# A rank for each chain of a static schedule, and a new order of the weight tiles

## The edit

The 28 weight tiles come in another order; each chain gets a rank of its own, numbered within its name in the order in which the chains are made (unit0 and unit1 are the two halves, unit2 and unit3 the block inverses of the head pairs; conv0 is gk0, conv1 gv0, and so on). Chains on one level share a rank.

```diff
-STREAM = [(tile[:-1], int(tile[-1])) for tile in """gk0 gv0 fk0 gk1 fq0 gq0 gv1 fv0 gq1 fq1 fq2 gq2 fq3 fk1 gk2 fv1 gv2 z0 z1 gk3 gv3 fk2 fv2 fk3 gq3 fv3 z2
-z3""".split()]
+STREAM = [(tile[:-1], int(tile[-1])) for tile in """gk0 gv0 fk0 gq1 fq0 gk1 gv1 fv0 gq0 fq2 fk1 fq1 fq3 gk2 fv1 gv2 gq2
+fk2 z1 gk3 z0 gv3 fv2 gq3 z2 fk3 fv3 z3""".split()]
...
-RANK = {n: i for i, n in enumerate("""conv gdnout xa x split woutf fv scan negs z att out gates tail norm fk fq attout q mem ff load unit
-load_x main parts acc""".split())}
+RANK = {n: i for i, level in enumerate("""conv7 ; conv1 ; conv4 ; fv1 attout0 ; parts0 ; gdnout0 ; conv5 ; conv2 ; unit2 ; conv6 ; fk3 unit3 ; ff0 ; scan0
+woutf0 ; out0 ; conv3 ; negs0 ; fv2 ; fv0 ; x0 ; acc0 q0 fk1 att0 z0 tail0 ; fk0 ; mem0 ; conv0 ; norm0 ; split0
+; xa0 fv3 unit0 unit1 ; load0 ; fk2 ; gates0 fq0 ; load_x0 ; main0""".split(";")) for n in level.split()}
 SLACK = 0.22
...
-    streams = []
+    streams, count = [], {}
 
     def stream(name, steps, chained):
-        streams.append([RANK[name], list(steps), chained, 0])
+        count[name] = count.get(name, -1) + 1
+        streams.append([RANK[name + str(count[name])], list(steps), chained, 0])
```

## What the kernel has to compute

```python
h = rms_norm(x, norm_mix_g)
fox_qkv, fox_f, gdn_qkv, gdn_b, gdn_a, gdn_z = split(h @ w_in)     # 3*512, 8, 3*512, 4, 4, 512
o_a = rms_norm(forgetting_attention(rms_norm(fq), rms_norm(fk), fv, fox_f + bias))     # 8 heads of 64
gqkv = silu(causal_depthwise_conv(gdn_qkv, conv_w))                                    # 4 taps
o_b = gated_delta_rule(l2_norm(gq), l2_norm(gk), gv, g, beta)                          # 4 heads of 128
o_b = rms_norm(o_b) * silu(gdn_z)
x = x + concat(o_a, o_b) @ w_out
x = x + cross_attention(rms_norm(x) @ w_cq, rms_norm(mem) @ w_ckv) @ w_co              # 4 heads of 128
x = x + square(relu(rms_norm(x) @ w_mlp1)) @ w_mlp2                                    # 4096 wide
```

## Where the time went without the edit

| | us |
|---|---|
| median of 3 runs (645.79 to 656.42) | 647.41 |
| profiled execution, its own time | 645.68 |
| its span, slowest core (630.3 to 643.5) | 643.5 |
| TensorE matmuls busy | 560.5 (87%) |
| VectorE busy | 380.9 (59%) |
| ScalarE busy | 252.4 (39%) |
| chain that ended last, share of TensorE | 77% |

### One profiled run, no edit

How to read it: one execution, slowest core, us unless ns; L and a number is a source line. 1 busy time by engine, 2 the same in 40 slices (tenths; PEclk the granted TensorE clock), 3 DMA queues, 4 the chain that set the end, 5 groups by cost and what they waited for, 6 DMA issues and landing times.

```text
span 643.5 us, 7367 instructions; the slowest of 8 cores (630.3 to 643.5 us)
## 1 busy us (share of the span) xinstructions
PE 560.5 (87%) x2782; PEld 429.0 (67%) x2790; DVE 380.9 (59%) x610; ACT 252.4 (39%) x467; POOL 27.4 (4%) x25
## 2 busy tenths in 40 slices
PE   2869985687999999799799999989896657999997
PEld 0538874466788987588577889865452243888885
DVE  5856889756655674657657645632212342688885
ACT  3246453523142141444432231332310342778873
POOL 3300007000000000000000000000000000000000
PEclk9979997988999999889799799989896968999999
DMA  7251120004010001201001000097304973599920
GB/s 226 94 173 66 34 98 25 9 33 165 0 34 2 2 33 35 65 34 66 2 33 34 34 33 2 8 324 289 131 0 154 326 304 114 208 327 327 361 101 33
DMA packets 9778, 69.72 MB, mean 108 GB/s; under 512 B 1136, under 2 KB 1392, under 8 KB 6800
## 3 DMA queue, kind: packets, MB, share of 16 engines
q1 hardware_dynamic: 9744, 69.26, 31.4%
HBM read 68.73 MB, written 0.52 MB: 108 GB/s over the span
## 4 chain that ended last, share of the span: by engine, by line
PE 77%; DVE 10%; DMA 6%; issue 3%; ACT 2%; POOL 1%; SPq 0%; DVEq 0%; ACTq 0%; POOLq 0%
PE ps L859 25%; PE ps L830 10%; PE ps L1148 7%; PE ps L1158 7%; PE ps L1063 5%; PE ps L824 4%; PE ps L1082 3%; PE ps L1050 3%; PE ps L1022 3%; DMA x_raw<-xt 2%; DMA block<-wblocks 2%; PE ps L1038 2%; PE ps L880 2%; PE ps L918 1%; PE ps L959 1%
## 5 line engine op out<-in xcount | busy, mean ns | idle before, releaser
L859 PE MATMUL ps<-x_hi,w_hi 128*128 128x512 f32 x256 | 109.1, 426 | 5.6 <-DVE w_lo L1643 4.7
L859 PE MATMUL ps<-x_hi,w_lo 128*128 128x512 f32 x256 | 102.9, 402 | 0.0
L859 PE MATMUL ps<-x_lo,w_hi 128*128 128x512 f32 x256 | 102.7, 401 | 0.0
L1919 DVE TENSOR_TENSOR part_lo<-block,part_hi 128x1024 fp32r<-128x1024 f32 x64 | 74.7, 1221 | 19.5 <-ACT part_hi L1452 19.5
L1452 ACT CAST part_hi<-block 128x1024 fp32r<-128x1024 f32 x64 | 62.9, 1045 | 7.0 <-PE ps L1148 3.7
L859 PEld LDWEIGHTS ps<-x_hi,w_hi 128*128 128x128 f32 x256 | 50.2, 196 | 15.9 <-DVE w_lo L1643 5.1
L859 PEld LDWEIGHTS ps<-x_hi,w_lo 128*128 128x128 f32 x256 | 49.7, 194 | 11.3
L859 PEld LDWEIGHTS ps<-x_lo,w_hi 128*128 128x128 f32 x256 | 50.0, 195 | 8.7 <-issue 0.2
L1063 PE MATMUL ps<-block,memT 128*128 128x512 f32 x64 | 32.2, 639 | 4.3 <-DMA block<-wblocks 2.3
L1369 ACT ACTIVATE probs<-ps,a_sc 128x1024 f32<-128x1024 f32 x8 | 8.9, 1116 | 51.2 <-DVE a_sc L1818 51.2
L1148 PE MATMUL ps<-part_hi,xg_hi 128*128 128x512 f32 x64 | 26.4, 413 | 2.4 <-DVE xg_lo L1880 2.4
(11 more groups left out here) (297 smaller groups left out, 1057.5 us busy)
## 6 DMA issues: line engine op xcount, KB each, us to landing
block<-wblocks SPq DMA_DIRECT2D x22, 2048.0 KB, 12.8
wraw<-wstream SPq DMA_DIRECT2D x28, 512.0 KB, 3.4
x_raw<-xt SPq DMA_DIRECT2D x8, 512.0 KB, 5.6
x_sq<-memtok SPq DMA_DIRECT2D x2, 512.0 KB, 5.1
memT<-memx SPq DMA_DIRECT2D x1, 1024.0 KB, 6.7
cst<-consts SPq DMA_DIRECT2D x1, 708.0 KB, 11.8
x_own<-x_mine SPq DMA_DIRECT2D x1, 512.0 KB, 18.9
out<-sq_t SPq DMA_DIRECT2D x2, 256.0 KB, 2.1
```

The costliest lines, as they stand in the source:

```text
L859: op = mm(bank(bank_of(last)), w[:, k, :], r[:, k, halves[h]], start=(k == 0 and a == 0), stop=(k == KT - 1 and a == 2))
L1919: tt_(part_lo[SLOT[B_FF + n // QUARTERS]][:, n % QUARTERS, :], raw_part(n), part_hi[:, n % HI_SLOTS, :].bitcast(F32), ALU.subtract).then_i ...
```

## Expected

The prediction took TensorE to bound the kernel, with the last 156 us a fixed chain. Its sum was 647.4 - 6 (own-token tiles) - 5 (kf and vf waits) + 3 (parts) = 639.4 us, between 626 and 651.

## Timing with the edit

New time over old: 0.924, so faster.

The changed kernel takes 597.6 us (median; 595.1 to 599.2), 0.924 of the time before, with a 95% interval of 0.918 to 0.930: some 49 us less. All times and ratios here are of executions in which no die was slowed by a lower clock than the other. The profiled execution has a span of 597.2 us for 643.5.

What follows compares the result with a forecast made beforehand.

Steps and rivals of the forecast that it cites:

- The last 156 us are a fixed chain; the order can only gain ahead of it.: Tail and MLP: same operations in the same places, so a new order gains only before them, where some 42 us are idle.
- Idle time as the only loss: From 87 to 487 us: TensorE busy 358 of 400 us, so some 42 us idle were counted as what order can gain.
- Cheap own-token tiles next to each other: 6 us: Around fq0 gq0 and z0 z1, TensorE outruns the weights; half of 12.7 us idle is gained, 6 us.
- Waits for kf and vf: 5 of 14.6 us: TensorE's waits for VectorE's DeltaNet results sum to 14.6 us; separate conv and unit ranks should save 5 us.
- Parts now outranks the tail: plus 3 us: In the tail's chain, where two part_lo already take 2.27 us, the higher rank of parts costs 3 us.
- The way to slower: gk1 and gv1 two tiles later: first inverse 8 us later, scan ends last, six parts delay the tail; 662 us.

## Review

### Why the prediction was wrong

The prediction was 639.4 us, between 626 and 651. The measured time is 597.6. The direction was right and so were some of the mechanisms, but 8 us were forecast and 49 came. The step that failed is how the order's gain was counted: as a share of TensorE's idle time ahead of the tail. The new tile list got 6 us of it, and alone it gave 44.

The main cause of the measured outcome is the list of the weight tiles: alone, with the old ranks, it gives 0.932 of the time, 44 of the 49 us, with TensorE idle 56.6 us for 83.0 and busy 545.6 us for 560.5. The ranks alone give 0.986, 9 us, and on top of the list 5 us. The list was taken apart in two ways. By what moves: with only the tiles of the core's own tokens (queries and output gates: gq, fq, z) in their new places, the old kernel takes 0.956 of its time, 28 us less; moving fk2 (attention keys, projected for all tokens) ahead of gk3 and gv3 as well gives the other 16. By where: the last 11 tiles in the new order, with the first 17 and the ranks as before, give 36 us, and the first 17, by difference, 8.

The two chains that w_out joins, the attention and the DeltaNet (the gated delta rule), must both be early. With the last 11 tiles alone in the new order both results came some 30 us earlier (431.7 us for 461.5, and 458.2 for 488.9). With the tile list old and the ranks new only one did: the DeltaNet's result stood ready at 446.5 us, but w_out had to wait for the attention's last head, which ended at 465.2.

**"The last 156 us are a fixed chain; the order can only gain ahead of it."** This is the premise of the step that failed. The length of the tail is indeed nearly fixed (from the DeltaNet's result to the end 154.6 us before, 153.6 after), but its operations are not (564 matmul records in it for 516), and it was not full: from w_out to the MLP TensorE was idle 16.7 of 48 us, at a granted clock of 0.78. The prediction counted only the 42 us of idle time ahead of the tail as what an order can win. But the DeltaNet's result came 45.3 us earlier, of which only 18.8 us are idle time and 26.5 us busy time. Busy time ahead of the tail can be won too, if it is work that only the tail needs. In the kernel before, eight steps of the cross-attention's value projection, 14 us by eight times 1.72, stood ahead of the DeltaNet's result, and the last product of its inverse stood behind eight more steps of such work. There, lowering the rank of these projections alone, with all of TensorE's first 350 steps the same, gave 15 us (0.977). In the changed kernel, forcing the eight value steps back ahead of the DeltaNet's result (and 4 us of other work with them) cost 20 us, a ratio of 0.955 to the kernel before in place of 0.924. This gain overlaps with that of the list, which by itself leaves only four of the eight steps ahead.

TensorE executed its matmuls in the order of the list: with the memory projections first, that product of the inverse started at 450.5 us; with their rank lowered it started at 428.0, so it had been ready and stood behind them. The Trainium skill, "PSUM — Partial Sum Buffer", section "Engine vs sequencer instructions", has it that matmuls start and complete in program order; the trace agrees. So "TensorE is 87% busy" said nothing of what it was busy with.

**Idle time as the only loss.** The sum had no term for the clock. The same matmul records took 560.5 us before and 543.3 after, so 17 us of the gain are busy time that went with the clock (mean 0.933 before, 0.969 after), on top of 29 us of idle time. From 260 to 380 us the granted clock was 0.91 with 10.9 us idle before, and 1.00 with 4.1 us idle after. The Trainium skill, "Advanced Engine Details and Errata", section "Clock Domains", says that the array's clock is gated to 1.2 GHz when it is idle; the traces agree, as the clock before was lower where TensorE was idle more (0.78 in the tail, with 16.7 of 48 us idle, for 0.91 with 10.9 of 120). A predicted gap of TensorE must be priced with its dip.

**Cheap own-token tiles next to each other: 6 us.** This is the term that was mis-sized most. The prediction took half of the idle time of two stretches, one around fq0 gq0 and one around z0 z1. Measured, the new places of these tiles alone give 28 us, 8 of them by the first 17 tiles and some 20, by difference, by the last 11. How those 20 divide between filled gaps, the clock and a shorter queue ahead of the DeltaNet's result was not measured. The waits for weight DMA, from which the term was read, are still in the chain of the changed kernel, 4.00 and 4.20 us for 4.05 and 4.34, so the gain did not come from shortening them. And the prediction had no term for fk2, a full-size tile brought forward into a stretch in which TensorE otherwise ran out of ready work: 16 us. Without it the stretch from 260 to 290 us is idle 7.1 us for 1.0, at 0.77 for 1.00 of the clock.

**Waits for kf and vf: 5 of 14.6 us.** Mis-sized: they fell to 0.8 us, so 13.8 us went. The prediction gave the credit to separate ranks. In the traces either half of the change does it: with the new ranks alone the two waits are 3.8 us, with the new list alone they are gone, and with only the last 11 tiles in the new order they are still 11.0. So in the list most of it is due to the first 17 tiles. A shorter wait is not a shorter kernel, though: with the new ranks alone it is only 9 us faster.

**"Parts now outranks the tail: plus 3 us."** It cost nothing that shows: the two part_lo in the chain of the tail take 2.36 us, for 2.27 before, and the tail became shorter.

**The way to slower** (gk1 and gv1 later, so the inverse later and the scan last) didn't happen, and it rested in part on a misreading: gk1 moves back by two tiles, but gv1 is the seventh tile in both lists. The second half of gk1 ended 5.2 us later, gv1 6.4 us earlier, and the last product of head 0's inverse, first half of the tokens, ended at 173.9 us for 200.4.

What stays open: the effects don't add up exactly. The list alone gives 44 us and the ranks alone 9, but both together 49 and not 53. And each rank or tile moved changes everything that a greedy scheduler does after it, so the prices hold for these edits and not for a rank in general.

### What to carry to other kernels

In a static order for an engine that works in order, sort busy time by when its result is needed, and not only by how busy the engine is: here eight steps that only the tail needs cost their full length ahead of the chain and nothing in the tail's gaps. They must stand in the gaps, though: with the rank of this work lowered in the old kernel, the join came 20 us earlier and the end only 15, with the five steps moved there all ahead of the tail's first projection. Look for the two or more chains that join before the tail, and choose the order of loads so that all of them end earlier; with only one of the two made early, by some 42 us, the kernel gained 9. Price a gap of TensorE with the clock that it loses as well.

### What the runs showed of the hardware

The clock went with the gaps, though not exactly. In stretches of 30 us of these kernels, the granted clock was 1.00 with 1.0 us idle, 0.83 with 5.6 us and 0.77 with 7.1 us, but before the change also 0.89 with 1.7 us idle, from 350 to 380 us; for whole kernels, TensorE's busy time for the same 2782 records was 543.3 us after the change (53.9 us idle), 560.5 before it (83.0 us idle) and 561.3 with the new ranks and the old list (75.9 us idle).

The changed kernel has a wait that shows what is left. VectorE too keeps the order of its list, and its multiplication of memT waits there for a DMA, ahead of the scan's vn:

```profile
405.71 2.29 DVE L1908 TENSOR_TENSOR memT<-memT,vec 128x2048 f32<-128x2048 f32 x1 [6.01 <-DMA memT<-memx]
407.92 0.34 DVE L1751 SCALAR_TENSOR_TENSOR vn<-ps,eu,vb 128x128 f32<-128x128 f32 x1
```

TensorE's next scan product is held up by it, and that is its longest wait after 90 us:

```profile
408.41 0.77 PE L966 MATMUL ps<-vn,kdB 128*128 128x128 f32 x2 [5.66 <-DVE vn L1751]
```
